# The last two pieces of each product by token tiles go tile by tile, and the norm behind it follows by tiles

### What is the reference?

```python
# x: (1, 256, 1024) fp32, D_MODEL 1024, two layers of a first block, then two of a second
def first_block(x, ...):
    for layer in range(2):
        mix = conv_mixers(x, ...) if layer == 0 else stick_breaking_attention(x, ...)
        x = layer_norm(ALPHA * x + mix, ln_mix_g[layer], ln_mix_b[layer])
        ffn = hierarchical_moe(x, ..., expert_w_up[layer], expert_w_down[layer])
        x = layer_norm(ALPHA * x + ffn, ln_ffn_g[layer], ln_ffn_b[layer])
    return x

def _rms(x, g):
    return x * lax.rsqrt(jnp.mean(x * x, axis=-1, keepdims=True) + RMS_EPS) * g

def second_block(x, p, ...):
    h = x
    for i in range(2):
        xn = _rms(h, norm_mix[i])
        h = h + (_mixer_ab(xn, ...) if i == 0 else _mixer_nsa(xn, ...))
        xn = _rms(h, norm_ffn[i])
        h = h + (silu(xn @ w_ffn_gate[i]) * (xn @ w_ffn_up[i])) @ w_ffn_down[i]
        gate = sigmoid(_rms(h, norm_ple[i]) @ w_ple_gate[i])
        h = h + gate * (p[i] @ w_ple_proj[i])
    return h
```

### What does the change do?

In each product by token tiles, the last two pieces are taken together: first both pieces for token tile 0, then both for token tile 1. The residual, the statistics and the scaling are reordered on VectorE and ScalarE so that they go by token tiles. In four stages the last product's `take` is one shorter, with a `take(1)` after the next stage's transposes in nsa, ffn0 and ffn1. The unread products ahead of the transposes go from 17 to 8 in ffn0, ple0, ffn1 and ple1, and from 30 to 22 in moe0 and moe1.

```diff
         def by_tokens(pe, name, lhs, n_chunks, banks, chunks, c0=0, ready=None):
-            for c in range(c0, c0 + n_chunks):
-                wh, wl, k = next_piece(pe, feed_pe[0])
-                if ready:
-                    for event in ready(c):
-                        pe.wait_ge(*event)
-                lh, ll = lhs(c)
+
+            end = c0 + n_chunks
+            steps = [[c] for c in range(c0, end)]
+            if end == chunks:
+                steps[-2:] = [[end - 2, end - 1]]
+            for step in steps:
+                taken = []
+                for c in step:
+                    taken.append(next_piece(pe, feed_pe[0]))
+                    if ready:
+                        for event in ready(c):
+                            pe.wait_ge(*event)
                 for tt in range(NT):
-                    for l, w, first, last in ((lh, wl, True, False), (lh, wh, False, False), (ll, wh, False, True)):
-                        for h in range(2):
-                            i = 2 * tt + h
-                            m = pe.matmul(ps[banks[i]][:, :], l[:, tt * P:tt * P + P], w[:, h * 512:h * 512 + 512],
-                                          start=c == 0 and first, stop=c == chunks - 1 and last)
-                            events = []
-                            if last and c == chunks - 1:
-                                events.append((name, i))
-                            if last and i == 3:
-                                events.append(("piece", k))
-                                events.append((name, "chunk", c))
-                            if events:
-                                m.then_inc(*mm_done.up(*events))
+                    for c, (wh, wl, k) in zip(step, taken):
+                        lh, ll = lhs(c)
+                        for l, w, first, last in ((lh, wl, True, False), (lh, wh, False, False), (ll, wh, False, True)):
+                            for h in range(2):
+                                i = 2 * tt + h
+                                m = pe.matmul(ps[banks[i]][:, :], l[:, tt * P:tt * P + P], w[:, h * 512:h * 512 + 512],
+                                              start=c == 0 and first, stop=c == chunks - 1 and last)
+                                events = []
+                                if last and c == chunks - 1:
+                                    events.append((name, i))
+                                if last and i == 3:
+                                    events.append(("piece", k))
+                                    events.append((name, "chunk", c))
+                                if events:
+                                    m.then_inc(*mm_done.up(*events))
 
...
 
-        WARM_BEFORE = {"moe0": 30, "stick": 24, "moe1": 30, "ab": 40, "nsa": 30}
+        WARM_BEFORE = {"moe0": 22, "stick": 24, "moe1": 22, "ab": 40, "nsa": 30}
         WARM_AFTER, WARM_ROUTER = 6, 12
...
                     pe.wait_ge(*act_done["ple0", "gate", 0])
-                kept_warm(pe, WARM_BEFORE.get(name, 17), 4)
+                kept_warm(pe, WARM_BEFORE.get(name, 8), 4)
             for tt in range(NT):
...
 
-        def residual_dve(dve, name, acc, scale, dst, banks=(0, 1, 2, 3)):
-            for tt in range(NT):
-                for h in range(2):
-                    i, sl = 2 * tt + h, slice(h * 512, h * 512 + 512)
-                    dve.wait_ge(*mm_done[acc, i])
-                    dve.scalar_tensor_tensor(dst[:, tt, sl], X[:, tt, sl], float(scale), ps[banks[i]][:, :], ALU.mult, ALU.add).then_inc(
-                        *vec_done.up((name, "half", i), (name, "tile", tt)))
+        def residual_dve(dve, name, acc, scale, dst, tt):
+
+            for h in range(2):
+                i, sl = 2 * tt + h, slice(h * 512, h * 512 + 512)
+                dve.wait_ge(*mm_done[acc, i])
+                dve.scalar_tensor_tensor(dst[:, tt, sl], X[:, tt, sl], float(scale), ps[i][:, :], ALU.mult, ALU.add).then_inc(
+                    *vec_done.up((name, "half", i), (name, "tile", tt)))
 
...
             for tt in range(NT):
+                if residual is not None:
+                    residual(tt)
                 for event in src(tt)[0]:
...
                     act.activation(R[:, tt, sl], X[:, tt, sl], ACT.Square, accum_out=nst[:, tt, h:h + 1]).then_inc(*act_done.up((name, "squares", tt)))
-            for tt in range(NT):
                 act.wait_ge(*vec_done[name, "mean", tt])
...
 
-        def rms_dve(dve, name):
-            for tt in range(NT):
+        def rms_dve(dve, name, residual):
+
+
+            def inverse(tt):
                 dve.wait_ge(*act_done[name, "squares", tt])
                 dve.tensor_scalar(nrs[:, tt:tt + 1], nst[:, tt, 0:1], nst[:, tt, 1:2], D * RMS_EPS, ALU.add, ALU.add).then_inc(*vec_done.up((name, "mean", tt)))
-            for tt in range(NT):
                 dve.wait_ge(*act_done[name, "root", tt])
...
+
+            def scaled(tt):
                 dve.wait_ge(*vec_done[name, "inverse", tt])
...
+
+            residual(0)
+            inverse(0)
+            residual(1)
+            scaled(0)
+            inverse(1)
+            scaled(1)
 
...
             dve.wait_ge(*tv_out["all"])
-            residual_dve(dve, "conv r", ("conv", "out"), ALPHA, R)
+
+        def conv_residual(dve, tt):
+            residual_dve(dve, "conv r", ("conv", "out"), ALPHA, R, tt)
 
...
             ab_softmax.dve(dve, beside)
-            take_dve(dve, 8)
-            residual_dve(dve, "ab r", ("ab", "out"), 1.0, X)
+            take_dve(dve, 7)
+
+        def ab_residual(dve, tt):
+            residual_dve(dve, "ab r", ("ab", "out"), 1.0, X, tt)
 
...
             stage_begins(act, act_done, "nsa")
+            take_act(act, 1)
             act.wait_ge(*small_in["nsa"])
...
             n_softmax.act(act, weighed)
-            take_act(act, 8)
+            take_act(act, 7)
 
...
             stage_begins(dve, vec_done, "nsa")
+            take_dve(dve, 1)
             dve.wait_ge(*small_in["nsa"])
...
             stage_begins(act, act_done, name)
+            take_act(act, 1)
             for j in range(FC // 2 + 1):
...
                 if j >= 1:
-                    take_act(act, 2)
+                    take_act(act, 2 if j < FC // 2 else 1)
                 if j < FC // 2:
...
                 if j >= 1:
-                    take_dve(dve, 2)
+                    take_dve(dve, 2 if j < FC // 2 else 1)
                 if j < FC // 2:
...
                     dve.tensor_tensor(f_lo[i], f_prod[i], f_hi[i].bitcast(F32), ALU.subtract).then_inc(*vec_done.up((name, "lo", j)))
-            residual_dve(dve, f"{name} r", (name, "down"), 1.0, X)
+
+        def ffn_residual(dve, name, tt):
+            residual_dve(dve, f"{name} r", (name, "down"), 1.0, X, tt)
 
...
             act.activation(p_hi, p_f, ACT.Copy).then_inc(*act_done.up((name, "hi")))
-            take_act(act, 8)
+            take_act(act, 9)
             for tt in range(NT):
...
                     act.activation(p_G[:, tt, h * 512:h * 512 + 512], ps[4 + i][:, :], ACT.Sigmoid).then_inc(*act_done.up((name, "gate", i)))
-            take_act(act, 2)
+            take_act(act, 1)
 
...
             take_dve(dve, 10)
-            for tt in range(NT):
-                for h in range(2):
-                    i, sl = 2 * tt + h, slice(h * 512, h * 512 + 512)
-                    dve.wait_ge(*act_done[name, "gate", i])
-                    dve.wait_ge(*mm_done[(name, "proj"), i])
-                    dve.tensor_tensor(p_G[:, tt, sl], p_G[:, tt, sl], ps[i][:, :], ALU.mult).then_inc(*vec_done.up())
-                    dve.wait_ge(*vec_done.last())
-                    dve.tensor_tensor(X[:, tt, sl], X[:, tt, sl], p_G[:, tt, sl], ALU.add).then_inc(*vec_done.up((f"{name} r", "half", i), (f"{name} r", "all")))
+
+        def ple_residual(dve, name, tt):
+            for h in range(2):
+                i, sl = 2 * tt + h, slice(h * 512, h * 512 + 512)
+                dve.wait_ge(*act_done[name, "gate", i])
+                dve.wait_ge(*mm_done[(name, "proj"), i])
+                dve.tensor_tensor(p_G[:, tt, sl], p_G[:, tt, sl], ps[i][:, :], ALU.mult).then_inc(*vec_done.up())
+                dve.wait_ge(*vec_done.last())
+                dve.tensor_tensor(X[:, tt, sl], X[:, tt, sl], p_G[:, tt, sl], ALU.add).then_inc(*vec_done.up((f"{name} r", "half", i), (f"{name} r", "all")))
 
...
-            layer_norm_dve(dve, "ln moe0", in_R("conv r"))
+            layer_norm_dve(dve, "ln moe0", in_R("conv r"), lambda tt: conv_residual(dve, tt))
...
-            rms_dve(dve, "rms ab")
+            rms_dve(dve, "rms ab", lambda tt: None)
             ab_dve(dve)
-            rms_dve(dve, "rms ffn0")
+            rms_dve(dve, "rms ffn0", lambda tt: ab_residual(dve, tt))
             ffn_dve(dve, "ffn0")
-            rms_dve(dve, "rms ple0")
+            rms_dve(dve, "rms ple0", lambda tt: ffn_residual(dve, "ffn0", tt))
             ple_dve(dve, "ple0")
-            rms_dve(dve, "rms nsa")
```

(29 more changed lines are left out.)

### What did one profiled run look like?

How to read it: one execution, slowest core, us unless ns; L and a number is a source line. 1 busy time by engine, 2 the same in 40 slices (tenths; PEclk the granted TensorE clock), 3 DMA queues, 4 the chain that set the end, 5 groups by cost and what they waited for, 6 DMA issues and landing times.

```text
span 2060.1 us, 35603 instructions
## 1 busy us (share of the span) xinstructions
PE 1731.5 (84%) x15142; PEld 1241.1 (60%) x15142; DVE 793.1 (38%) x1684; ACT 634.7 (31%) x1182; POOL 38.7 (2%) x68
## 2 busy tenths in 40 slices
PE   7989676667779998767777678999999898899998
PEld 7975333333338765333333336769998687589996
DVE  5963111110115563101101006665555546755555
ACT  4431000000013541100001004564444544744443
POOL 0000000000000000000000000010000100000000
PEclk9999888898889999988888888999999998999999
DMA  8278999999995259999999996444554542245550
GB/s 297 83 312 355 418 418 419 416 419 419 419 418 198 102 224 361 419 419 418 416 418 419 419 419 216 177 131 163 190 189 155 151 169 70 63 154 186 186 180 26
DMA packets 84841, 568.07 MB, mean 276 GB/s; under 512 B 9439, under 2 KB 13791, under 8 KB 18079
## 3 DMA queue, kind: packets, MB, share of 16 engines
q1 hardware_dynamic: 79888, 549.63, 67.6%
q0 software_dynamic: 4784, 16.04, 3.0%
HBM read 564.54 MB, written 1.10 MB: 275 GB/s over the span
## 4 chain that ended last, share of the span: by engine, by line
PE 52%; DMA 34%; DVE 8%; ACT 3%; issue 2%; POOL 0%; DVEq 0%; SPq 0%; ACTq 0%; POOLq 0%
DMA ring<-in_expert_w_down 20%; DMA ring<-in_expert_w_up 13%; PE ps L427 12%; PE ps L944 6%; PE ps L448 6%; PE ps L449 6%; PE ps L450 6%; PE ps L471 6%; PE ps L928 1%; PE ps L951 1%; DVE wlo L382 1%; ACT whi L376 1%; DVE arena L1667 1%; PE ps L507 1%; PE ps L695 1%
## 5 line engine op out<-in xcount | busy, mean ns | idle before, releaser
L382 DVE TENSOR_TENSOR wlo<-ring,whi 128x1024 fp32r<-128x1024 f32 x272 | 330.8, 1225 | 325.4 <-ACT whi L376 325.2
L944 PE MATMUL ps<-ring,arena 128*32 128x256 f32 x3904 | 298.1, 434 | 143.5 <-DMA ring<-in_expert_w_down 50.8
L376 ACT ACTIVATE whi<-ring 128x1024 fp32r<-128x1024 f32 x272 | 286.4, 1059 | 374.1 <-PE ps L450 200.6
L448 PE MATMUL ps<-XHL,wlo 128*128 128x256 f32 x1024 | 293.9, 287 | 15.5 <-DVE arena L2007 9.3
L944 PEld LDWEIGHTS ps<-ring,arena 128*32 128x32 f32 x3904 | 120.3, 120 | 290.2 <-issue 91.8
L449 PE MATMUL ps<-XHL,whi 128*128 128x256 f32 x1024 | 292.3, 285 | 0.0
L450 PE MATMUL ps<-XHL,whi 128*128 128x256 f32 x1024 | 292.1, 285 | 0.0
L448 PEld LDWEIGHTS ps<-XHL,wlo 128*128 128x128 f32 x1024 | 199.1, 194 | 18.8 <-DVE arena L2007 9.5
L1308 DVE COPY arena<-ps 128x256 f32<-128x256 f32 x64 | 27.2, 424 | 473.8 <-PE ps L944 473.8
L449 PEld LDWEIGHTS ps<-XHL,whi 128*128 128x128 f32 x1024 | 199.2, 194 | 0.9
L450 PEld LDWEIGHTS ps<-XHL,whi 128*128 128x128 f32 x1024 | 199.0, 194 | 0.0
(11 more groups left out here) (329 smaller groups left out, 2036.7 us busy)
## 6 DMA issues: line engine op xcount, KB each, us to landing
ring<-in_expert_w_up SPq DMA_DIRECT2D x148, 1024.0 KB, 20.5
ring<-in_expert_w_down SPq DMA_DIRECT2D x96, 1024.0 KB, 21.3
arena<-in_expert_w_up SPq DMA_DIRECT2D x60, 1024.0 KB, 20.5
R<-in_expert_w_up SPq DMA_DIRECT2D x38, 1024.0 KB, 20.4
arena<-in_expert_w_down SPq DMA_DIRECT2D x24, 1024.0 KB, 20.5
ring<-in_w_ffn_gate SPq DMA_DIRECT2D x22, 1024.0 KB, 4.9
ring<-in_w_ffn_up SPq DMA_DIRECT2D x22, 1024.0 KB, 4.8
ring<-in_w_ffn_down SPq DMA_DIRECT2D x22, 1024.0 KB, 4.9
```

Of the source, the lines that this page charges most:

```text
L376: act.activation(hi, src, ACT.Copy).then_inc(*w_hi.up(k))
L382: dve.tensor_tensor(lo, src, hi.bitcast(F32), ALU.subtract).then_inc(*w_lo.up(k))
L448: pe.matmul(o, wl[:, c, cs_], XH[:, x, :], start=(x == 0), stop=False)
L944: m = pe.matmul(dst[WIN * j:WIN * j + WIN, :], x, w[:, 256 * j:256 * j + 256], start=first, stop=last)
```

### How long did it take before?

| what | value |
|---|---|
| median of 3 runs (range) | 2062.17 us (2060.54 to 2066.35) |
| the profiled execution: time / span | 2061.97 / 2060.1 us |
| mean granted TensorE clock | 0.919 of full speed |
| PE busy, share of span | 1731.5 us, 84% |
| DVE / ACT busy | 793.1 us, 38% / 634.7 us, 31% |
| chain that ended last: PE / DMA / DVE / ACT | 52% / 34% / 8% / 3% |
| DMA, mean over the span | 276 GB/s |

### What did the forecast say?

TensorE bounds until a product ends, then the VectorE/ScalarE boundary chain; expert weights bind between. 6.0 + 1.5 + 1.35 - 3.2 - 1.7 - 0.5 = 3.4 us won, thus 2058.8 us; range 2053.5 to 2064.0.

### What happened to the run time?

The kernel needs nearly the same time, 0.21% less.

| | before | changed |
|---|---|---|
| median | 2060.76 us | 2059.27 us |
| range, runs | 2058.3 to 2066.35, 20 | 2052.09 to 2062.71, 20 |
| profiled execution: time / span | 2061.97 / 2060.1 us | 2062.49 / 2060.7 us |
| mean granted TensorE clock of it | 0.919 | 0.913 |
| PE busy / DVE / ACT | 1731.5 / 793.1 / 634.7 us | 1724.5 / 794.8 / 633.8 us |

The recorded ratio is 0.9979 (95% interval 0.997 to 0.9988), which is 4.3 us less, 2.5 to 6.2. The two medians of the table are only 1.5 us apart, the means of the runs (2061.3 and 2058.3 us) 3.0 us, so the size of the gain is loosely known from this comparison. The profiled execution of the changed kernel is 0.6 us longer than that of before, so the spans show nothing of the gain: it has to be read boundary by boundary.

The account below looks back on a forecast made before the run.

Parts of the forecast that it names:

- 1.5 us at each of four RMS boundaries, 6.0 in all: At four product ends, tile 0's residual, statistics and root hide under TensorE; last scaling at 1390.35 instead of 1391.88.
- 2 us at the layer norms, perhaps swallowed in part, so 1.5: The two layer norms' VectorE chains start some 1.0 us sooner: 2 us, part perhaps swallowed by the expert stream, so 1.5.
- The last residual 1.35 us sooner: The last residual starts 1.35 us sooner, counted as 1.35 us won.
- 1.6 us lost in each gate stage (ple0, ple1), since one piece less is split ahead: Two ready pieces last 5.4 us, the third is ready at about 7.0: 1.6 us lost, twice, 3.2.
- 1.7 us lost behind ple0: A late gate piece starts VectorE's residual some 0.8 us later; with roots between residuals, ple0's end boundary costs 1.7 us.
- 0.5 us lost ahead of ab: The second block's first norm gets its second root between two scalings: 0.5 us lost.
- The dropped warming products cost nothing: At the boundaries, the dropped products (17 take 4.04 us, 8 take 1.9) end when first transposes can start, costing nothing.
- the way to the slower side: Lower granted clock behind the thinner warming, after several boundaries: some 8 us lost, 2067 us; slower by over 0.3% has 0.10.

### Why was the prediction right, and where its terms were off?

The forecast was 2058.8 us, 3.4 us less than the 2062.17 us known then, and 2059.27 us was measured, inside the forecast range. The main cause of the outcome is the one it named. With the last two pieces of a product taken tile by tile, tile 0's residual begins 2.75 us ahead of the product's end instead of 0.23, and its norm runs under TensorE; VectorE is free for it since one weight piece less is split in front of it. The four boundaries into ffn0, ple0, ffn1 and ple1, where an RMS norm follows, are 1.75 to 1.78 us shorter, and the two into moe0 and moe1, with a layer norm, 1.2 us each. With the order inside the products alone put back, the kernel took 0.21% or 4.3 us more than before. About all of that is, by an estimate from its rows, a lower granted clock at four boundaries that then took 4.5 us longer, so the rest of the change by itself is worth about nothing. With the order by tiles the kernel took 0.21% less than before in the first comparison (0.12 to 0.30%) and 0.32% less when timed again (0.19 to 0.45%).

That the two numbers meet so closely is partly luck. From product's end to next product, and with the lengths of the two gate stages, the profile accounts for 7.4 us and not 3.4, and the repeated comparison measured 6.6 us. The first one gave 4.3 us by its ratio (2.5 to 6.2) and 1.5 us between its medians, with 2060.76 us for the kernel before instead of 2062.17. Why it lies lower stays open. Part of it may be the clock: the mean granted clock of the changed kernel was 0.9154 over those 20 runs and 0.9166 over the 12 later ones, that of the kernel before 0.9175 and 0.9176 in later comparisons. The longer nsa stage of the first profile (188.3 instead of 186.0 us, at a clock of 0.87 instead of 0.90) does not explain it, as nsa took 188.1 us in the profile of the repeated comparison too.

- *1.5 us at each of four RMS boundaries, 6.0 in all.* Right in kind, low in size: 1.77 each, 7.1 in all. The scaling of tile 1 begins 3.17 us behind the product's end, where the forecast's 1390.35 meant 3.39 against 4.92 before. Where the clock stayed up, 1.28 us of it went when the order inside the products was put back, and 0.48 stayed: the change also shortens the last `take` ahead of these boundaries, so VectorE no longer splits a piece right in front of the residual. The forecast counts the shorter feed as a cost alone.
- *2 us at the layer norms, perhaps swallowed in part, so 1.5.* It was 2.4 us, and nothing of it swallowed that shows: with 62 instead of 22 unread products, the two expert stages began 12.8 us late in all and the kernel took 14 us longer (10 to 18).
- *The last residual 1.35 us sooner.* It ended 2.6 us behind the last product instead of 3.9: 1.3.
- *1.6 us lost in each gate stage (ple0, ple1), since one piece less is split ahead.* The mechanism was right, but the term was too large: 1.0 and 1.1 us. The forecast took 7.0 us to the third piece from the start of the split before; in the changed kernel TensorE had the piece at 6.5 us, as `p` was taken up 3.65 us behind the first product and not 4.14. With a piece split ahead of the wait for `p`, TensorE's waits of 0.72 and 0.82 us for the third piece are gone, both stages are 1.0 and 1.1 us shorter, and the kernel took 0.40% less than before (0.25 to 0.56%).
- *1.7 us lost behind ple0.* Right in sign, 0.94 measured. VectorE began its residual with the product's end, 0.2 us later against it than before, where 0.8 was forecast; the norm by tiles, with the root's round trip between the two residuals, took the other 0.7. At this one boundary the order by tiles costs time: with the order put back it took 11.49 us, with it 12.81, and before 11.87.
- *0.5 us lost ahead of ab.* The scalings stand 2.01 us apart instead of 1.52, as forecast, but only 0.2 us of that reached ab's first product (5.49 us behind the first transposes instead of 5.29).
- *The dropped warming products cost nothing.* True of the changed kernel at the RMS boundaries, where eight products just fill the time to the first transposes, but not by itself. In the kernel before, the same counts left TensorE idle for 2.1 to 2.2 us ahead of the transposes, at four boundaries the granted clock fell to the lower level, and the kernel took 0.21% or 4.3 us more, at a mean clock of 0.9137 instead of 0.9175. This is the way to the slower side that the forecast put at some 8 us. In the changed kernel the norm got shorter together with the warming, and in its first profile the clock was 1.00 at all these boundaries; in the second it fell at one, into moe0, which took 12.51 us instead of 11.65.

The Trainium skill, page "TensorE: Matmul & The Clock Gate", section "What's actually happening", has the array's clock gated between two levels by a monitor of its activity that runs freely, not restarted by the kernel, so that where a change falls varies from run to run. The trace agrees: with the same idle gap of 0.93 to 0.94 us ahead of the first eight transposes into moe0, the second eight took 1.97 us in one execution of the changed kernel and 1.09 us in another.

### What carries over to other kernels?

Where an elementwise chain follows a product of several token tiles, finish the tiles one after the other over the last pieces of the contraction. What is won is the head start less the round trips that the order by tiles now exposes: here the residual began 2.52 us sooner and the chain behind it was 0.76 us longer, which leaves 1.76. Look also at what the elementwise engine does at that moment: the head start is only had if it is free by then. Count the pieces that are split ahead whenever the order at a boundary changes, and take the next one before a wait that has nothing to do with it, not behind it. Shorten the filler in front of a chain only by as much as the chain gets shorter. Filler that ends when the next real product can start cost nothing here; gaps of 0.9 to 2.3 us cost clock at some boundaries and not at others.

### What did the runs show of the hardware that was not expected?

- In the kernel before with fewer unread products, TensorE was idle for 2.14 us ahead of eight transposes and 1.62 us behind them. The granted clock went from 1.00 over 0.92 to 0.56 in the stretch that followed, 1.2 GHz for most of it, and the next eight took 1.97 us instead of 1.09. With 0.32 and 1.62 us it stayed at 1.00 in the profile of the kernel before. In the same execution a gap of 2.20 us cost nothing into ffn0 and ffn1 (clock 1.00, 8.99 and 8.95 us), while the same gap into ple0 and ple1 went with a clock of 0.82 and 0.3 us more.
- The nsa stage took 188.3 us in the first profile of the changed kernel and 188.1 in the second, at a clock of 0.87, and 184.3 us at 0.90 in the kernel with late expert stages, which differs from it only far ahead of nsa. Such stretches hide a change of a few us in a single span.
